# Page numbers of key and value loads, read without bounds

**Profile.** How to read it: one execution, slowest core, us unless ns; L and a number is a source line. 1 busy time by engine, 2 the same in 40 slices (tenths; PEclk the granted TensorE clock), 3 DMA queues, 4 the chain that set the end, 5 groups by cost and what they waited for, 6 DMA issues and landing times. The chain is left out here.

```text
span 1167.3 us, 26209 instructions
## 1 busy us (share of the span) xinstructions
PE 1118.5 (96%) x10579; PEld 977.3 (84%) x10579; DVE 674.6 (58%) x1215; ACT 493.4 (42%) x968; POOL 383.1 (33%) x321
## 2 busy tenths in 40 slices
PE   7999999899999999899989999999999999999897
PEld 6889888799759988789945479999999889888796
DVE  6362355855999589975344545497355272245742
ACT  6543376643434121123244444332444352367643
POOL 5545222243314331115300035355335245312330
PEclk9999999999999999999999999999999999999998
DMA  5235234223406788684589952232230325333212
GB/s 176 91 109 163 91 109 150 89 75 106 143 19 193 226 262 263 219 286 155 182 325 395 354 169 73 73 109 78 94 108 3 109 76 164 106 117 119 91 37 77
DMA packets 127792, 168.86 MB, mean 145 GB/s; under 512 B 20384, under 2 KB 93480, under 8 KB 127663
## 3 DMA queue, kind: packets, MB, share of 16 engines
q1 hardware_dynamic: 115609, 152.59, 40.0%
q10 hardware_dynamic: 12062, 14.59, 3.6%
HBM read 150.70 MB, written 16.81 MB: 144 GB/s over the span
## 5 line engine op out<-in xcount | busy, mean ns | idle before, releaser
L720 POOL TENSOR_TENSOR w_lo<-raw,w_hi 128x512 fp32r<-128x512 f32 (+2 forms) x267 | 360.5, 1381 | 708.0 <-ACT w_hi L1484 707.9
L756 PE MATMUL psum<-h_hi,w_hi 128*128 128x272 f32 x1616 | 471.1, 292 | 7.0 <-DVE h_lo L2408 4.6
L758 PE MATMUL psum<-h_hi,w_lo 128*128 128x272 f32 x1616 | 467.4, 289 | 0.7 <-issue 0.7
L757 PE MATMUL psum<-h_lo,w_hi 128*128 128x272 f32 x1616 | 464.9, 288 | 0.0
L756 PEld LDWEIGHTS psum<-h_hi,w_hi 128*128 128x128 f32 x1616 | 303.3, 188 | 20.2 <-issue 15.5
L757 PEld LDWEIGHTS psum<-h_lo,w_hi 128*128 128x128 f32 x1616 | 303.7, 188 | 0.5 <-issue 0.4
L758 PEld LDWEIGHTS psum<-h_hi,w_lo 128*128 128x128 f32 x1616 | 302.9, 187 | 0.9 <-issue 0.9
L1484 ACT ACTIVATE w_hi<-raw 128x1024 fp32r<-128x1024 f32 (+1 forms) x137 | 135.5, 1034 | 121.7 <-PE psum L758 79.7
L756 PE MATMUL psum<-w_hi,h_hi 128*128 128x512 f32 (+2 forms) x352 | 124.2, 353 | 1.6 <-DVE dsa_score_s L2502 0.8
L758 PE MATMUL psum<-w_hi,h_lo 128*128 128x512 f32 (+2 forms) x352 | 120.9, 344 | 1.1 <-issue 1.1
L757 PE MATMUL psum<-w_lo,h_hi 128*128 128x512 f32 (+2 forms) x352 | 120.9, 343 | 0.0
(11 more groups left out here) (331 smaller groups left out, 1395.8 us busy)
## 6 DMA issues: line engine op xcount, KB each, us to landing
smp_keys<-in_cache_k_dram SPq DMA_DIRECT2D x128, 256.0 KB, 3.4
raw<-in_gla_w_in_dram SPq DMA_DIRECT2D x23, 1024.0 KB, 5.4
spare<-in_cache_v_dram SPq DMA_DIRECT2D x36, 512.0 KB, 7.3
raw<-in_dsa_w_in_dram SPq DMA_DIRECT2D x17, 1024.0 KB, 5.9
raw<-in_cache_v_dram SPq DMA_DIRECT2D x28, 512.0 KB, 7.1
gla_s_in<-in_state_gla_dram SPq DMA_DIRECT2D x16, 512.0 KB, 7.9
raw<-in_gla_w_out_dram SPq DMA_DIRECT2D x8, 1024.0 KB, 6.9
out_dram<-gla_s_in ACTq DMA_DIRECT2D x16, 512.0 KB, 4.5
```

The costliest lines, as they stand in the source:

```text
L720: pool.tensor_tensor(copies(key, pair_view(w_lo, key)[:, k]), raw_copies(key, k), copies(key, pair_view(w_hi, key)[:, k].bitcast(F32)), AL ...
L756: pe.matmul(out, lh, rh, start=start, stop=False)
L757: pe.matmul(out, lh, rl, start=False, stop=False)
L758: return pe.matmul(out, ll, rh, start=False, stop=stop)
```

**Old kernel.**

| what | before |
|---|---|
| median of three runs, us | 1170.52 (1167.74 to 1170.66) |
| profiled execution, us | 1169.12 |
| its span, us | 1167.3 |
| TensorE busy over the span | 1118.5 us (96%) |
| VectorE / ScalarE / GpSimd busy | 58% / 42% / 33% |
| granted TensorE clock, mean | 0.996 |
| 400 to 420 us: TensorE / VectorE busy, DMA share | 19.94 / 9.37 us, 0.85 |
| 480 to 500 us: TensorE / VectorE busy, granted clock | 16.11 / 19.48 us, 0.91 |
| 580 to 600 us: TensorE busy, DMA share | 14.76 us, 0.59 |
| 600 to 640 us: TensorE busy, DMA share | 38.83 us, 1.03 |

**Reference program.**

```python
def dsa_sample_attend(q, k_new, v_new, iq, iw, ik_new, cache_k, cache_v, cache_ik, page_table):
    ...
    idx, valid = indexer_select(iq, iw, ik_all, q_pos, jnp.arange(L), topk)
    ...
    phys = take_rows(page_table, p_pos // ps)
    off = p_pos % ps
    ...
    k_sel = jnp.where(is_new, take_rows(k_new, n_pos), cache_k[phys, off].astype(k_new.dtype))
    v_sel = jnp.where(is_new, take_rows(v_new, n_pos), cache_v[phys, off].astype(v_new.dtype))
    return sparse_attend(q, k_sel, v_sel, valid)
```

**Modification.** The page number is read into the register without a declared range. The range for the indexer's pages, in `old_keys`, stays.

```diff
                         else:
                             grp, pg, part = key[2] // (2 * NPAGE), key[2] // 2 % NPAGE, key[2] % 2
                             col = (4 * grp + 2 * part + x) * NPAGE + pg
-                        r = sp.value_load(ptab[0:1, col:col + 1], min_val=0, max_val=cache_k.shape[1] - 1)
+                        r = sp.value_load(ptab[0:1, col:col + 1])
                         if kind == "K":
                             page = cache_k[0, bass.ds(r, 1)].rearrange("a p h e -> (a p) (h e)")\
                                 [:, part * BLK:(part + 1) * BLK]
```

**Forecast.** TensorE, not the issuing queue, was taken to set the pace from 400 to 700 us. About 1 us from value waits, 2 or 3 from transposed keys and half from the clock were summed to 4 to 5 us: 1166 us, range 1160 to 1171.5.

**Outcome.** Run time went down by 0.51%.

| | before | after |
|---|---|---|
| median of 22 runs each, us | 1171.04 (1167.37 to 1175.41) | 1164.72 (1161.40 to 1170.91) |
| ratio after / before | | 0.9949, 95% interval 0.9938 to 0.9960 |
| profiled execution's span, us | 1167.3 | 1163.6 |
| its mean granted TensorE clock | 0.996 | 0.993 |

The ratio is 6.0 us (4.7 to 7.3 us) of 1171. The spans of the two profiled executions are only 3.7 us apart. TensorE's last matmul on a value page starts at 669.7 us instead of 675.1, 5.4 us earlier; some 1.6 us of this are lost behind the stage with the change, where the granted clock from 920 to 940 us is 0.91 after and 1.00 before.

A forecast was written before the change was run, and what follows sets the result against it.

The forecast's parts named there:

- the term for the value pages: TensorE's three waits for value pages, 5.4 us in all, give back about 1 us.
- Most of the saved work is off the path: Issuing queue: most of the 33 us of removed register operations and assertions, 192 times each, does not shorten the kernel.
- Key pages let VectorE start its saturated stretch earlier: VectorE passes its 10.6 us idle time at 400 to 420 us earlier; 2 or 3 us off waits for transposed keys.
- The extra half microsecond from the clock: Matmuls at the lower clock behind the longest wait for transposed keys get about half a microsecond shorter.
- The waits after 480 us are not on the path: VectorE waits 28.8 us for key pages after 480 us, but TensorE only 4.6 us there for transposed keys.
- A value pair lands 0.4 us sooner: Value stage: a pair of value loads lands some 0.4 us sooner, so three value waits give back about 1 us.
- Crowding on the DMA engines: Closer loads crowd DMA engines 0.85 busy, first pages land later, value waits double: near 1175 us; slower had chance 0.12.

**Why the prediction was right, and where it was not.**

**The main cause.** The kernel became 6.0 us faster (ratio 0.9949, 0.9938 to 0.9960) mainly because the loads of key pages leave their queue faster: VectorE transposes the keys earlier, and TensorE's matmuls on the transposed keys (the key scores) end 3.7 us earlier. With the range dropped for the 128 key loads alone it was 3.9 us faster (2.2 to 5.5), and TensorE's last key scores started at 565.63 us instead of 569.84; with the range dropped for the 64 value loads alone it was 1.6 us faster with zero within the interval, and the last key scores did not move (569.97 us).

The other 2 us or so are open. In the traces they are a pause of 0.69 us of TensorE at 575 us, without a cause in any row, and a wait of 1.30 us for a value page at 599.61 us, which the trace of before has and the trace after has not. The wait is also gone with the key loads alone freed, where the first eight value loads into that buffer kept their check and left at the same distances from TensorE's first value matmul as before; so the change at the value loads doesn't explain it. The timed runs alone don't exclude that every freed load counts alike (6.0 us times its share of the 192 lies in the interval of every run); the end of the key stage does speak against it, as it moves only where all key loads are freed.

**The total: right, a little low.** Forecast were 1166 us and 4 to 5 us of gain; measured were 1164.72 us and 6.0. The terms named in the forecast (1 us for value pages, 2 or 3 for transposed keys, half a microsecond for the clock) add up to 3.5 to 4.5 us, not 4 to 5. That the total came out near is in part luck: the key stage gave 3.7 us, the term for the value pages was not borne out, and the 2 us behind the key stage were in no term.

**Most of the saved work is off the path: right.** The prediction put 33 us of removed operations against a gain of a few us. The removed share was even larger: value loads now follow each other after 0.81 us instead of 1.10, which is 56 us over 192 loads, because 0.12 us per load of time that no row shows went with the two recorded operations (0.152 and 0.018 us). The queue spends 33 us of it waiting for buffers that TensorE has yet to read (38.5 us before at this line, 71.9 after), and 18 us waiting at the weight loads (422.9 and 440.5 us).

**Key pages let VectorE start its saturated stretch earlier: right, and a little larger than forecast.** The prediction had the idle time of VectorE at 400 to 420 us shrink and the scores on transposed keys gain 2 to 3 us and half a microsecond from the clock. VectorE's transpose of 421.46 us starts at 417.50, and TensorE's scores of 501.64 us at 498.29: 3.35 us, with all key loads freed alone 3.8 us. The extra half microsecond from the clock is not seen: from 480 to 500 us the granted clock is 0.91 before and after, within it 0.50 (the level of 1.2 GHz) from 492 to 494 us before and 0.55 from 488 to 490 us after, and the long wait ahead of that only went from 3.74 to 3.45 us.

**The waits after 480 us are not on the path: this step failed.** The prediction set aside VectorE's 28.8 us of waiting for key pages after 480 us, because TensorE lost only 4.6 us there. That holds for the kernel as it was. With the range dropped for the first 80 key loads alone, those up to 479 us, the scores of 501.64 us came 3.1 us earlier as forecast, but the next ones waited 2.05 us for a page and those of 521.10 us started at 521.55; the last ones started at 569.85, as before. The burst of 24 loads from 480 us on, with its check, took 34.8 us (31.3 without it), and it became the next limit as soon as the chain reached it early. With the last 48 or 80 key loads freed and the first ones not, the last scores did not move either (569.91 and 569.92 us). In these starts the gain of the keys needs both parts. The times of the three runs, 1.4 us faster (zero within the interval), 1.8 and 2.0, are too uncertain to add to it.

**A value pair lands 0.4 us sooner: not borne out.** With the value loads alone freed, eight of them left the queue in 5.99 us instead of 8.05, but TensorE's wait for the second pair was 3.40 us instead of 3.22. From 600 to 620 us the DMA share is 1.03 and the traffic 408 to 409 GB/s, before and after; with the whole change the value loads take 7.7 us to land instead of 7.1 to 7.3. That they wait in the DMA engines when issued closer together fits this, but with the values alone freed the median landing was 6.7 to 6.8 us, so it is not shown. TensorE's waits for value pages fell from 5.4 to 3.3 us in the whole change, 1.3 us of it the wait that is gone with the key loads alone as well. The difference between the whole change and the keys alone, 6.0 against 3.9 us, leaves some 2 us for the values by the times, but their intervals (4.7 to 7.3 and 2.2 to 5.5) overlap. Part of it can be the clock: its mean is 0.9941 over the runs of the whole change and 0.9927 over those with the keys alone, and over the former 0.001 less clock goes with about 0.8 us, so an estimate of 1 us. The last wait for value pages is 0.28 us with the whole change, 1.18 with the keys alone and 0.91 before, but 1.10 with the values alone.

**Crowding on the DMA engines, the way to a slower kernel: it did not happen.** The forecast's way to 1175 us was that loads issued closer together land later and the waits for value pages double; these waits fell from 5.4 to 3.3 us. The landings became longer, 3.4 to 3.7 us for keys, but less than the issue became shorter over a burst: 16 key loads took 14.1 us from 418 us on instead of 18.1.

On the size of an issue the Trainium skill, in "DMA: Bandwidth & Descriptors" under "Issuing engines are not separate DMA queues", says that the time a sequencer takes to start a DMA is usually small relative to the DMA itself. This case's trace does not bear that out for the 256 KB loads: before, one followed the other after 1.11 us (median), a third of the 3.4 us from issue to landing, and at the 408 GB/s of the value stage 262,144 bytes would take 0.64 us, an estimate. In the bursts of keys it is the issue that sets the pace, as they became shorter with it.

**What to carry to other kernels.**

Cost a load that takes its address from a register by the spacing of its issues in a burst, not by the duration of its recorded operations: here the check was recorded at 0.17 us and cost 0.29. If that spacing times the number of loads is longer than the bytes need at the rate the trace reaches elsewhere, the queue paces the stage, and work taken from between two issues can reach an engine that waits for the pages; in the stage where the DMA engines were already full (share 1.03) no gain from it was clear of zero. A wait that costs nothing today can become the limit once the work ahead of it comes earlier: before counting a gain upstream, follow the chain to its next wait, and see whether the same change moves that one too.

**What had not been expected of the hardware.**

After nearly the same wait for value pages TensorE's clock fell in some executions and not in others. The windows of 4 us right behind that wait (TensorE busy, weight loads, VectorE, ScalarE, GpSimd, then the granted clock, the DMA share and GB/s), before:

```profile
592.00:596.00 4.00, 3.57 (x23) 1.46 (x23) 0.73 (x4) 0.44 (x2) 0.00 (x0) 1.00 0.93 349
```

and after:

```profile
588.00:592.00 4.00, 4.00 (x22) 1.25 (x15) 0.15 (x1) 0.00 (x0) 0.00 (x0) 0.68 1.02 414
```

TensorE had waited 3.22 us before and 2.98 us after, the shorter wait ahead of the lower clock; the value matmuls took 0.62 us in the one and up to 1.10 us in the other. With the keys alone freed the wait was 2.97 us and the clock stayed at 1.00; with the values alone it was 3.40 us and the clock 0.50, the level of 1.2 GHz. With the first 80 and with the last 80 key loads freed the wait was 3.08 us in both, and the 4 us behind it were at 1.00 in the one and at 0.57 in the other. With the keys alone freed the clock fell behind a wait of only 1.18 us, the last one for value pages: the 16 matmuls there took 3.56 us instead of 1.92. Such dips make up much of the spread between runs: over the 22 runs after, the mean granted clock goes from 0.987 (1170.91 us) to 0.998 (1161.94 us), more than the change itself is worth. The Trainium skill, in "TensorE: Matmul & The Clock Gate" under "HAM oscillation — how this bites in real kernels", describes a TensorE that goes back to its lower clock after waits for DMA; the falls named here come behind such a wait, and the traces show that waits of about 3 us can go either way.
